# A transformer block on one core: another interleaving of two kinds of attention heads, a second evacuating engine for some of them, and query tiles loaded in the block before

## The chip, the core and the metric

The kernel runs on 1 core of one Trainium2 chip. A core has a matrix engine (TensorE, PE in the profile, with its weight loads shown as PEld), VectorE (DVE), ScalarE (ACT), GpSimd (POOL) and SyncE (SP), each with an instruction queue of its own that runs in order; they wait for each other by semaphores. The metric is device microseconds (us) of one execution: 2512.83 us as the median of 3 runs (2512.7 to 2515.2).

## What is computed

One layer over 1024 tokens of width 1024, all in float32:

```python
mod = silu(c) @ w_ada + b_ada                       # six vectors: sh1, sc1, gt1, sh2, sc2, gt2
h   = rms_norm(x, g_norm1) * (1 + sc1) + sh1
mix = hybrid_mixer(h)       # 8 latent heads: softmax(q k^T) v, q and k 96 wide, v 64 wide
                            # 4 differential heads: (softmax(q1 k1^T) - lam softmax(q2 k2^T)) v, v 128 wide,
                            #   rms-normed per head; both side by side @ w_out
x = x + gt1 * mix
h = rms_norm(x, g_norm2) * (1 + sc2) + sh2
y = moe_ffn(h)              # top 4 of 32 experts, clamped SwiGLU
out = rms_norm(x + gt2 * y, g_final)
```

A query sees the keys of its own chunk of 64 tokens and of all earlier ones.

## The kernel before

The program has two blocks, and a barrier between them. The first projects the eight token tiles of 128 rows one after the other (up to 392 us) and writes each tile's turned queries to two scratch tensors in device memory, `q_scr` (latent heads) and `dq_scr` (differential heads). The second does attention with the output projection and the routing, then the experts (from about 914 us) and the final norm.

Attention runs over five *supers*: token tiles (3), (4, 2), (5, 1), (6, 0), (7). Tile t needs t+1 key blocks, so each super but the first has 8 blocks in all, the first 4. In a super each of 12 *units* is one head: latent heads L0 to L7 (`u` 0 to 7) and differential heads D0 to D3 (`u` 8 to 11). `attention_plan` writes a list of steps that all engines walk in the same order, each doing its part:

- S: TensorE computes the scores into half of the four `scores` banks (lines 1150 latent, 1163 both halves of a differential head at once, which needs all earlier exponentials done); VectorE masks and takes the row maxima (1506, 1508); ScalarE takes the exponential (1382), one of four buffers.
- W (differential only): VectorE combines the two halves with lambda (1517 to 1523); `s_mixw` tells TensorE.
- T: TensorE turns the probabilities, 4 blocks to a group, alternately into banks 4 and 5 (1176); a group waits until the group two before it is evacuated. VectorE evacuates bank 4 (1538), ScalarE bank 5 (1394).
- PV: TensorE multiplies by the values into bank 6 (1188, 1191); VectorE scales and stores (1547).
- The *tail* of a tile of the super before, in pieces between the units: `sq` and `headnorm` (VectorE and GpSimd), `oT` (turn the output, 1128), `mix0` and `mix1` (output projection, 1214, VectorE 1586), `norm` (1592), `xT` (1128), `router` (1226), `rank` (1236), `slots` (VectorE 1622 to 1629, then GpSimd's scatter).
- `gate` (TensorE 1231, VectorE 1607 and 1610) once, in super 0: it spreads gt1 over the partitions, and GpSimd then scales `w_out` by it (1039).

VectorE and ScalarE take each step where the list has it. In every super the order is D0 L0 D1 L1 D2 L2 D3 L3 L4 L5 L6 L7, T stands before the PV of the unit before, and scores run one or two units ahead. SyncE loads the queries of super s (lines 966, 967) after it has stored the tiles of super s-1 (958, 960).

Of the kernel before, what the change touches and what calls it, by code (L numbers as in the profile page):

```python
# [112 lines left out]
UNITS = (HM, 0, HM + 1, 1, HM + 2, 2, HM + 3, 3, 4, 5, 6, 7)  # L113
ITEMS = [(u, half) for u in UNITS for half in range(1 if u < HM else 2)]


def item(s, u):

    return len(ITEMS) * s + ITEMS.index((u, 0))


def unit_number(s, u):

    return len(UNITS) * s + UNITS.index(u)


def unit_of(n):

    s, r = divmod(n, len(ITEMS))
    return s, ITEMS[r][0]  # L130


def opens_pair(n):

    return ITEMS[n % len(ITEMS)][0] >= HM and ITEMS[n % len(ITEMS)][1] == 0


def attention_plan():

    units = [(s, u) for s in range(NS) for u in UNITS]  # L140
    alone = ((1, "oT"), (3, "mix0"), (4, "mix1"), (6, "norm"), (7, "xT"), (8, "router"), (9, "rank"), (11, "slots"))
# [3 lines left out]
    heads = ((8, "sq", 0), (9, "headnorm", 0), (9, "sq", 1), (10, "headnorm", 1))  # L145
# [23 lines left out]
    for n, (s, u) in enumerate(units):  # L169
        last = item(s, u) + (0 if u < HM else 1)  # L170
        while scored <= last:
            put("S", scored // 16, scored)
            scored += 1
        if not n:
            put("W", s, u)
        while scored < 16 * NS and scored + opens_pair(scored) <= last + 2:
            put("S", scored // 16, scored)
            scored += 1
        put("T", s, u)
        if n:  # L180
# [7 lines left out]
        for when, kind, part in heads:  # L188
            if when == at and part < len(SUPERS[s]):
                put(kind, ORDER.index(SUPERS[s][part]), 0)  # L190
# [11 lines left out]
    return steps  # L202


def hybrid_block(nc, x, c, positions, w_ada, b_ada, g_norm1, w_in, g_q_norm, w_uq, g_kv_norm, w_ukv,
# [17 lines left out]
    with ExitStack() as ctx:  # L223
# [134 lines left out]

        names = ("pKV pQ pDQ pDK pDV tKV tQ up0 up1 uq0 uq1 tDQ tDK tK0 tK1 tN0 tN1 "
# [13 lines left out]
        with nc.Block() as block:  # L373
# [42 lines left out]
            def _(pool):  # L416
# [23 lines left out]
                def root(count, col):  # L440
                    pool.wait_ge(s_var, count)
                    pool.tensor_tensor(st1[:, col:col + 1], st1[:, col:col + 1], mhalf[:, 0:1], ALU.pow).then_inc(s_rstd, 1)

                root(1, 3)
                with pool.Fori(0, NT) as t:
                    root(t * 3 + 2, 4)
                    root(t * 3 + 3, 5)
                    root(t * 3 + 4, 3)

# [182 lines left out]
            def _(v):  # L632
# [165 lines left out]
        at = work  # L798
        wout, at = carve(arena, at, KD, D)
        pbuf, at = carve(arena, at, 4, D)  # L800
        pT, at = carve(arena, at, 2, KD, P)
        qTb, at = carve(arena, at, 4, HM, P)
        dqTb, at = carve(arena, at, 4, HD, P)
        oT, at = carve(arena, at, KD, P)
        xb, at = carve(arena, at, 2, D)
        xh, at = carve(arena, at, D)
        h2T, at = carve(arena, at, KD, P)
        wr, at = carve(arena, at, KD, NE)
        br, at = carve(arena, at, NE)
        nmax, at = carve(arena, at, 16)  # L810
        sums, at = carve(arena, at, 16)
        inv, at = carve(arena, at, 8)
        fac, at = carve(arena, at, 8)
        st2, at = carve(arena, at, 16)
        lg, at = carve(arena, at, NE)
        v8, at = carve(arena, at, 8)
        i8, at = carve(arena, at, 8)
        i8f, at = carve(arena, at, TOPK)
        hot, at = carve(arena, at, TOPK, NE)
        chosen, at = carve(arena, at, NE)  # L820
        earlier, at = carve(arena, at, NE)
        slot_f, at = carve(arena, at, NE)
        w4, at = carve(arena, at, 8)
        s4f, at = carve(arena, at, TOPK)
        slots, at = carve(arena, at, 2, TOPK)
        entry, at = carve(arena, at, 2, TOPK, 2)
        sq, at = carve(arena, at, HD, P)
        assert at <= route_at, (at, route_at)
        o_sb, at = carve(arena, ARENA - 4 * D, 2, 2, D)
        assert 4 * D <= (NW - in_kv) * SLOT  # L830
        i8 = i8.bitcast(U32)
        slots = slots.bitcast(I32)
        entry_i, entry_f = entry.bitcast(I32), entry
# [4 lines left out]
         s_st, s_var2, s_rstd2, s_v2, s_top, s_ew, s_chosen, s_slot, s_cnt) = map(sem, (  # L838
             "s_w2 s_scores s_max s_exp s_mixw s_T s_ev4 s_ev5 s_pv s_oev s_on s_m7 s_m7ev s_xh "
             "s_st s_var2 s_rstd2 s_v2 s_top s_ew s_chosen s_slot s_cnt").split())  # L840
        s_q = [sem("s_q0"), sem("s_q1")]
# [25 lines left out]
        def queries(s):  # L867

            return sum(32 * len(SUPERS[q]) for q in range(s % 2, s + 1, 2))
# [78 lines left out]
        with nc.Block() as block:  # L948
            @block.sync
            def _(sp):  # L950
# [11 lines left out]
                for s in range(NS):  # L962
                    if s >= 2:
                        sp.wait_ge(s_scores, 16 * (s - 1))
                    for part, t, _, _ in parts_of(s):
                        sp.dma_start(qTb[0:QK, s % 2 * 2 + part].rearrange("p h n -> p (h n)"), q_scr[t, 0:QK]).then_inc(s_q[s % 2], 16)
                        sp.dma_start(dqTb[:, s % 2 * 2 + part].rearrange("p h n -> p (h n)"), dq_scr[t]).then_inc(s_q[s % 2], 16)
# [147 lines left out]
            def _(pe):  # L1115
# [21 lines left out]
                for kind, i, u, g0 in steps:  # L1137
                    if kind == "S":
                        n = u
                        _, u = unit_of(n)  # L1140
                        if n % 16 == 0:
                            pe.wait_ge(s_q[i % 2], queries(i))
# [54 lines left out]
                    elif kind == "oTm":  # L1197
                        pe.wait_ge(s_oev, (HM + HD) * super_of(i) + UNITS.index(3) + 1)
# [173 lines left out]
            def _(act):  # L1372
                for kind, i, u, g0 in steps:
# [11 lines left out]
                    elif kind == "T":  # L1385
                        U = unit_number(i, u)
                        for g in range(g0, g0 + blocks_in(i) // 4):
                            if g % 2 == 0:
                                continue
                            k0 = 4 * (g - g0)  # L1390
                            act.wait_ge(s_T, g + 1)
                            if U >= 2:
                                act.wait_ge(s_pv, U - 1)
                            act.activation(pT[:, U % 2, k0:k0 + 4, :].rearrange("p k n -> p (k n)"), bank[5][:, :],
                                           ACT.Copy).then_inc(s_ev5, 1)
# [85 lines left out]
            def _(v):  # L1481
                link = Chain(v, s_v2, 0)
                link(v.memset(earlier, 0.0))
                v.scalar_tensor_tensor(a2, mods[:, 32:40], 1.0, cols[:, R_G2:R_G2 + KD], ALU.add, ALU.mult).then_inc(s_gt1, 1)

# [12 lines left out]
                for kind, i, u, g0 in steps:  # L1498
# [25 lines left out]
                    elif kind == "T":  # L1524
# [25 lines left out]
                    elif kind == "sq":  # L1550

                        v.wait_ge(s_oev, (HM + HD) * super_of(i) + UNITS.index(HM + HD - 1) + 1)
# [51 lines left out]
                    elif kind == "gate":  # L1604
                        if i == 0:
                            for k in range(KD):
                                v.tensor_scalar(o_sb[:, 1, 0, k * P:(k + 1) * P], ident, mods[:, 16 + k:17 + k], None,
                                                ALU.mult).then_inc(s_gt1, 1)
# [161 lines left out]
```

## Time and profile before

| what | us |
|---|---|
| median of 3 runs | 2512.83 |
| the profiled execution's own time | 2514.09 |
| its span, first to last instruction | 2512.3 |
| first block, to TensorE's last matmul in it | 392 |
| attention, first scores to first expert | 402 to 914 |
| TensorE busy in the span | 2355.2 (94%) |
| VectorE, ScalarE, GpSimd busy | 921.3, 479.5, 242.5 |

Busy time of matmuls is modelled and takes in their overlap, so a stage is better read by where TensorE waits and by the distance from one start to the next. The clock column is the granted share of TensorE's full 2.4 GHz: 0.5 is 1.2 GHz.

### The profile page before, as it was taken

To read this page: it belongs to the slowest core of one execution; us is meant where nothing else is said; L and a number is where in the kernel's file an instruction comes from. 1 tells how busy PE (TensorE), PEld (TensorE's weight loads), DVE (VectorE), ACT (ScalarE), POOL (GpSimd) and SP (SyncE) were. 2 spreads that over 40 slices of the span, in tenths; PEclk is the share of its full clock that TensorE was granted. 3 is DMA by queue.
4 is the path that set the end of the run, shared out by engine and by line. 5 is a ranking of instruction groups with operands and counts; after the bars stand their busy time and mean duration, and the time that the engine had idled before them with its cause. 6 is when DMAs were issued, how large, how long until landed. Compare 5 with 4: busy or idle time off the path is not lost.

```text
span 2512.3 us, 32543 instructions
## 1 busy us (share of the span) xinstructions
PE 2355.2 (94%) x12232; PEld 1702.0 (68%) x12232; DVE 921.3 (37%) x2479; ACT 479.5 (19%) x1218; POOL 242.5 (10%) x276
## 2 busy tenths in 40 slices
PE   6999996889899869999999999999999999999993
PEld 3555553565665559999999999999954444444441
DVE  4555554674765432222222222222222222222222
ACT  1121212343333111111111111111111111111112
POOL 0000001110110110000100101111010101000001
PEclk9999998899999979999999999999999999999997
DMA  9222224010110078667777788788899999999984
GB/s 363 82 79 74 73 79 136 1 47 35 38 62 26 18 260 297 238 234 245 256 258 255 257 269 280 267 280 289 294 335 355 356 350 362 353 354 352 357 302 150
DMA packets 276419, 547.52 MB, mean 218 GB/s; under 512 B 11518, under 2 KB 45908, under 8 KB 274364
## 3 DMA queue, kind: packets, MB, share of 16 engines
q1 hardware_dynamic: 261888, 507.48, 56.9%
q0 software_dynamic: 13104, 37.64, 6.3%
q8 instruction: 89, 1.46, 0.2%
q10 hardware_dynamic: 1292, 0.57, 0.1%
q14 instruction: 46, 0.38, 0.0%
HBM read 506.48 MB, written 39.17 MB: 217 GB/s over the span
## 4 chain that ended last, share of the span: by engine, by line
PE 62%; DMA 1%; issue 0%; POOL 0%; DVE 0%; SPq 0%; POOLq 0%; DVEq 0%
PE scores L1280 23%; PE scores L1321 16%; PE bank L1298 11%; PE bank L1341 8%; PE scores L1253 2%; PE bank L1264 1%; PE bank L1312 1%; DMA arena<-in_g_final_dram 0%; DMA x_acc<-arena 0%; POOL arena L1112 0%; DVE arena L1742 0%; DMA arena<-x_hat,arena 0%; SPq L1024 0%; POOLq L849 0%; DVEq L948 0%
## 5 line engine op out<-in xcount | busy, mean ns | idle before, releaser
L1280 PE MATMUL scores<-arena 128*128 128x136 f32 (+10 forms) x4352 | 573.9, 293 | 0.0
L1280 PEld LDWEIGHTS scores<-arena 128*128 128x128 f32 x4352 | 570.3, 196 | 0.0
L1321 PE MATMUL scores<-arena 128*128 128x512 f32 x960 | 420.5, 592 | 0.0
L1321 PEld LDWEIGHTS scores<-arena 128*128 128x128 f32 x960 | 179.2, 189 | 215.8 <-issue 215.8
L1298 PE MATMUL bank<-arena 128*128 128x136 f32 (+10 forms) x2176 | 291.4, 292 | 0.0
L1298 PEld LDWEIGHTS bank<-arena 128*128 128x128 f32 x2176 | 285.1, 189 | 0.0
L1341 PE MATMUL bank<-arena 128*128 128x512 f32 x480 | 213.7, 593 | 0.0
L1707 DVE TENSOR_SCALAR arena<-scores,arena 128x136 f32<-128x136 f32 (+10 forms) x136 | 51.2, 376 | 405.0 <-PE scores L1280 405.0
L497 PE MATMUL scores<-arena 128*128 128x512 f32 (+2 forms) x512 | 185.9, 524 | 3.8 <-ACT arena L564 3.8
L1441 ACT ACTIVATE arena<-arena 128x136 f32<-128x136 f32 (+10 forms) x136 | 45.0, 331 | 583.3 <-DVE arena L1707 583.3
L497 PEld LDWEIGHTS scores<-arena 128*128 128x128 f32 x512 | 97.5, 192 | 86.5 <-issue 57.7
L1341 PEld LDWEIGHTS bank<-arena 128*128 128x128 f32 x480 | 87.7, 190 | 93.5 <-issue 90.2
L1677 DVE TENSOR_TENSOR arena<-scores,arena 128x512 f32<-128x512 f32 x60 | 41.5, 692 | 298.6 <-PE scores L1321 298.6
L1720 DVE TENSOR_SCALAR arena<-bank,arena 128x136 f32<-128x136 f32 (+10 forms) x136 | 59.3, 436 | 248.7 <-PE bank L1298 248.7
L1382 ACT ACTIVATE arena<-scores,arena 128x512 f32<-128x512 f32 (+7 forms) x128 | 93.9, 737 | 227.9 <-DVE arena L1508 227.6
L1069 POOL DMA_INDIRECT x_acc<-arena x49 | 76.9, 1569 | 570.3 <-issue 471.9
L1062 POOL DMA_INDIRECT arena<-x_hat,arena x50 | 48.6, 972 | 847.5 <-PE scores L1253 831.4
L1424 ACT ACTIVATE arena<-scores,arena 128x128 f32<-128x128 f32 (+11 forms) x264 | 101.6, 470 | 122.4 <-PE scores L1253 122.4
L1214 PE MATMUL bank<-arena 128*128 128x512 f32 x256 | 119.1, 617 | 4.2 <-DVE arena L1586 2.4
L1456 ACT ACTIVATE arena<-arena 128x256 f32<-128x256 f32 x60 | 25.0, 417 | 499.3 <-DVE arena L1679 499.3
L1508 DVE TENSOR_REDUCE arena<-scores 128x1 f32<-128x512 f32 (+7 forms) x128 | 97.0, 758 | 4.4
L1214 PEld LDWEIGHTS bank<-arena 128*128 128x128 f32 x256 | 48.6, 196 | 62.3 <-issue 55.0
(264 smaller groups left out, 2193.5 us busy)
## 6 DMA issues: line engine op xcount, KB each, us to landing
arena<-in_w_gate_up_dram SPq DMA_DIRECT2D x128, 2048.0 KB, 9.0
arena<-in_w_down_dram SPq DMA_DIRECT2D x64, 2048.0 KB, 9.0
arena<-in_w_ada_dram SPq DMA_DIRECT2D x33, 512.0 KB, 3.8
arena<-in_b_gate_up_dram SPq DMA_DIRECT2D x15, 1024.0 KB, 9.8
arena<-in_x_dram SPq DMA_DIRECT2D x17, 512.0 KB, 3.8
arena<-in_w_ada_dram SPq DMA_DIRECT2D x4, 2048.0 KB, 18.6
arena<-in_b_down_dram SPq DMA_DIRECT2D x15, 512.0 KB, 12.5
arena<-in_w_in_dram SPq DMA_DIRECT2D x3, 2048.0 KB, 21.6
```

The costliest lines, as they stand in the source:

```text
L497: m = pe.matmul(bank[b][:, 0:n], hT[:, k, :], win[:, k, lo:lo + n], start=(k == 0), stop=(k == KD - 1))
L1069: pool.indirect_dma_start(x_acc, bass.IndirectOffsetOnAxis(ap=idx[0:rows_, at_, b, 0:1], axis=0), y[0:rows_, b, :], None, compute_op=ALU.a ...
L1214: m = pe.matmul(b[:, :], oT[:, k, :], wout[:, k, h * 512:(h + 1) * 512], start=(k == chunks[0]), stop=(k == chunks[-1]))
L1280: m = pe.matmul(bank[j % 4][:, half * 256:half * 256 + n], w_slot[j // JP][:, k, lo:lo + 255:2], xT[:, k, 0:n], start=(k == 0), stop=(k == ...
L1298: m = pe.matmul(bank[4 + m_ % 2][:, 0:n], w_slot[NJ + m_ // MP][:, k, lo:lo + P], actT[:, k, 0:n], start=(k == 0), stop=(k == KD - 1))
L1321: m = pe.matmul(bank[q][:, :], xT[:, k, 0:P], w_slot[q][:, k, :], start=(k == 0), stop=(k == KD - 1))
L1341: m = pe.matmul(bank[4 + q][:, :], actT[:, k, 0:P], w_slot[NJ + q][:, k, :], start=(k == 0), stop=(k == KD - 1))
L1382: m = act.activation(exps_of(n, b0 * P, (b0 + kb) * P), scores_of(n, b0 * P, (b0 + kb) * P), ACT.Exp, bias=nmax[:, c_:c_ + 1], scale=1.0, ...
L1424: m = act.activation(xT[:, k, 0:n], bank[g][:, kk * CAP:kk * CAP + n], ACT.Identity, bias=sh2[:, k:k + 1], scale=a2[:, k:k + 1])
L1508: m = v.tensor_reduce(nmax[:, c_:c_ + 1], scores_of(n, b0 * P, hi), AX_X, ALU.max, negate=True)
L1707: v.tensor_scalar(gate_t[:, 0:n], b[:, 0:n], bc[:, 0, j:j + 1], LIMIT, ALU.add, ALU.min).then_inc(s_gate, 1)
L1720: v.tensor_scalar(yT[:, m_, 0:n], bank[4 + m_ % 2][:, 0:n], bc[:, 2, m_:m_ + 1], gt2[:, m_:m_ + 1], ALU.add, ALU.mult).then_inc(s_yev, 1)
```

## The change

1. Supers 0 to 3 take the units in another order, `SPREAD`: D0 L0 L1 D1 L2 L3 D2 L4 L5 D3 L6 L7. Super 4 keeps the old one (`LAST`).
2. Before a differential unit's T stands the PV of the unit before; before a latent unit's T nothing (T first, then PV, as it was).
3. `sq` and `headnorm` of a super's tiles move to the end of it and the first three units of the next (`late`), except in super 4. A lone tile's `oT` comes one unit later.
4. VectorE and ScalarE walk `vector_plan(steps)`: the pieces of a tail are held back until the next T, PV or turn, so S and W in between go first.
5. ScalarE evacuates both banks of a differential unit's T, VectorE none of them.
6. The queries of super 0 are loaded in the first block, by GpSimd's queue, once that block's last use of the memory beneath them is over. The eight small products that `gate` begins with (line 1607) are made when the second block starts.

```diff
-UNITS = (HM, 0, HM + 1, 1, HM + 2, 2, HM + 3, 3, 4, 5, 6, 7)
+SPREAD = (HM, 0, 1, HM + 1, 2, 3, HM + 2, 4, 5, HM + 3, 6, 7)
+LAST = (HM, 0, HM + 1, 1, HM + 2, 2, HM + 3, 3, 4, 5, 6, 7)
+def units_of(s):
+    return LAST if s == NS - 1 else SPREAD
...
-    alone = ((1, "oT"), (3, "mix0"), ...
+    alone = ((2, "oT"), (3, "mix0"), ...
-    heads = ((8, "sq", 0), (9, "headnorm", 0), (9, "sq", 1), (10, "headnorm", 1))
+    heads = ((8, "sq", 0), (9, "headnorm", 0))
+    late = ((11, 0, "sq", 0), (0, 1, "headnorm", 0), (1, 1, "sq", 1), (2, 1, "headnorm", 1))
...
+        if n and u >= HM:
+            put("PV", *units[n - 1])
         put("T", s, u)
-        if n:
+        if n and u < HM:
             put("PV", *units[n - 1])
...
+TAILS = ("gate", *MIXES, "norm", "router", "rank", "slots", "sq", "headnorm")
+BANKED = ("gate", *MIXES, "router", "rank")
+def vector_plan(steps):
+    plan, held = [], []
+    for step in steps:
+        if step[0] in TAILS:
+            if step[0] in BANKED and any(kind in BANKED for kind, *_ in held):
+                plan += held
+                held = []
+            held.append(step)
+            continue
+        if step[0] in ("T", "PV", *TURNS):
+            plan += held
+            held = []
+        plan.append(step)
+    return plan + held
...
 # GpSimd, end of the first block
+                pool.wait_ge(ev["up1"], now(NT - 1))
+                pool.wait_ge(ev["uq1"], now(NT - 1))
+                pool.wait_ge(ev["stored"], now(SUPERS[0][0]))
+                for part, t, _, _ in parts_of(0):
+                    pool.dma_start(qTb[0:QK, part]..., q_scr[t, 0:QK]).then_inc(s_qf, 16)
+                    pool.dma_start(dqTb[:, part]..., dq_scr[t]).then_inc(s_qf, 16)
...
 # TensorE
-                        if n % 16 == 0:
+                        if n == 0:
+                            pe.wait_ge(s_qf, 32 * len(SUPERS[0]))
+                        elif n % 16 == 0:
                             pe.wait_ge(s_q[i % 2], queries(i))
...
 # ScalarE, step T
-                            if g % 2 == 0:
+                            if g % 2 == 0 and u < HM:
                                 continue
-                            act.activation(pT[...], bank[5][:, :], ACT.Copy).then_inc(s_ev5, 1)
+                            act.activation(pT[...], bank[PTB[g % 2]][:, :], ACT.Copy).then_inc((s_ev4, s_ev5)[g % 2], 1)
...
 # VectorE, step T
-                            if g % 2:
+                            if g % 2 or u >= HM:
                                 continue
```

TensorE's order at the start of super 2, from the scores of D0 (line 1163) on. 1176 turns, 1188 and 1191 are PV of a latent and a differential unit, 1150 latent scores:

```order
L1163 MATMUL scores<-arena 128x512 x2
L1163 MATMUL scores<-arena 128x256 x4
L1176 MATMUL bank<-arena 128x128 x8
L1188 MATMUL bank<-arena 128x64 x8
L1150 MATMUL scores<-arena 128x512
L1150 MATMUL scores<-arena 128x256 x2
L1176 MATMUL bank<-arena 128x128 x8
L1188 MATMUL bank<-arena 128x64 x8
L1163 MATMUL scores<-arena 128x512 x2
L1163 MATMUL scores<-arena 128x256 x4
```

and in the changed kernel, where 1216 is a differential unit's scores, 1203 a latent one's, 1229 the turns, 1241 and 1244 the PVs and 1179 a turn of a tail:

```order
L1216 MATMUL scores<-arena 128x256 x4
L1229 MATMUL bank<-arena 128x128 x8
L1241 MATMUL bank<-arena 128x64 x8
L1203 MATMUL scores<-arena 128x512
L1203 MATMUL scores<-arena 128x256 x2
L1203 MATMUL scores<-arena 128x512
L1203 MATMUL scores<-arena 128x256 x2
L1241 MATMUL bank<-arena 128x64 x8
L1229 MATMUL bank<-arena 128x128 x16
L1244 MATMUL bank<-arena 128x128 x8
L1179 MATMUL bank<-arena 128x128 x8
L1216 MATMUL scores<-arena 128x512 x2
```

Two latent scores now follow the differential ones instead of one. The PV of the unit before has moved ahead of D0's turns, and D0's eight turns and L0's eight (the row with x16) stand side by side with nothing between.

ScalarE's order at the same place, from the four exponentials of D0 (two halves, two tiles; 1382 are exponentials, 1394 evacuations):

```order
L1382 ACTIVATE arena<-scores,arena 128x768
L1382 ACTIVATE arena<-scores,arena 128x256
L1382 ACTIVATE arena<-scores,arena 128x768
L1382 ACTIVATE arena<-scores,arena 128x256
L1394 ACTIVATE arena<-bank 128x512
L1382 ACTIVATE arena<-scores,arena 128x768
L1382 ACTIVATE arena<-scores,arena 128x256
L1394 ACTIVATE arena<-bank 128x512
```

and changed (1435 exponentials, 1447 evacuations):

```order
L1435 ACTIVATE arena<-scores,arena 128x768
L1435 ACTIVATE arena<-scores,arena 128x256
L1447 ACTIVATE arena<-bank 128x512
L1435 ACTIVATE arena<-scores,arena 128x768
L1435 ACTIVATE arena<-scores,arena 128x256
L1435 ACTIVATE arena<-scores,arena 128x768
L1435 ACTIVATE arena<-scores,arena 128x256
L1447 ACTIVATE arena<-bank 128x512 x3
```

The evacuations of D0 (the first two of the x3; the third is half of L0) now stand behind the exponentials of two latent units. Before, one of them stood behind one latent unit's exponential and the other was VectorE's.

## Rows read from the trace of the kernel before

**Rows 1.** the profile page, share of the chain that ended last, by engine
```profile
PE 62%; DMA 1%; issue 0%; POOL 0%; DVE 0%; SPq 0%; POOLq 0%; DVEq 0%
```

**Rows 2.** windows per super: length, busy us (x) per engine, PE clock, DMA, GB/s
```profile
402.27:455.47 53.20, 38.10 (x161) 23.36 (x161) 34.61 (x84) 14.88 (x37) 19.98 (x9) 0.79 0.35 114
455.47:539.86 84.39, 77.92 (x432) 54.12 (x431) 54.04 (x146) 33.28 (x88) 2.52 (x3) 0.92 0.11 35
539.86:645.54 105.68, 95.13 (x521) 66.65 (x520) 64.24 (x179) 37.34 (x100) 11.31 (x13) 0.97 0.14 43
645.54:747.87 102.33, 91.98 (x522) 64.30 (x521) 64.53 (x183) 37.35 (x100) 11.02 (x12) 1.00 0.11 38
```

**Rows 3.** timeline, change of blocks: start, us, line, [idle before <-releaser]
```profile
390.97 1.08 PE L557 MATMUL scores<-arena 128*96 128x128 f32 x8 [0.48 <-DVE arena L654]
396.77 0.09 DVE L1483 MEMSET arena<- 128x32 f32 x1 [4.06 <-PEq L373]
402.27 2.08 PE L1163 MATMUL scores<-arena 64*128 64x512 f32 x4 [10.21 <-DMA arena<-dq_scr]
...
425.05 2.01 PE L1231 MATMUL bank<-arena 128*128 128x512 f32 x2 [4.15 <-DVE arena L1607]
```

**Rows 4.** timeline, all engines, super 2, from D0 to D1
```profile
539.86 2.00 PE L1163 MATMUL scores<-arena 64*128 64x512 f32 x12
545.16 1.99 PE L1150 MATMUL scores<-arena 96*128 96x512 f32 x6 [0.55 <-ACT arena L1382]
546.68 0.59 ACT L1394 ACTIVATE arena<-bank 128x512 f32<-128x512 f32 x1
548.75 1.09 PE L1176 MATMUL bank<-arena 128*128 128x128 f32 x8 [1.60 <-DVE arena L1520]
550.08 0.11 DVE L1506 MEMSET scores<- 64x64 f32 x1
551.79 0.90 ACT L1382 ACTIVATE arena<-scores,arena 128x768 f32<-128x768 f32 x1 [4.52 <-DVE arena L1508]
553.29 2.00 PE L1163 MATMUL scores<-arena 64*128 64x512 f32 x12 [1.72 <-ACT arena L1382]
```

**Rows 5.** timeline, TensorE, two stretches without a wait
```profile
525.68 1.90 PE L1150 MATMUL scores<-arena 96*128 96x512 f32 x6
530.02 1.92 PE L1226 MATMUL bank<-arena 128*128 128x32 f32 x16
...
678.30 2.00 PE L1163 MATMUL scores<-arena 64*128 64x512 f32 x12
682.95 7.04 PE L1214 MATMUL bank<-arena 128*128 128x512 f32 x16
689.82 1.89 PE L1150 MATMUL scores<-arena 96*128 96x512 f32 x6
```

**Rows 6.** timeline, VectorE and GpSimd, tile 3's heads
```profile
422.47 0.75 DVE L1520 SCALAR_TENSOR_TENSOR arena<-arena 128x512 f32<-128x512 f32 x1
431.80 9.72 POOL L1039 TENSOR_TENSOR arena<-arena 128x1024 f32<-128x1024 f32 x4 [34.76 <-DVE arena L1610]
436.51 2.79 DVE L1520 SCALAR_TENSOR_TENSOR arena<-arena 128x512 f32<-128x512 f32 x1
```

**Rows 7.** timeline, TensorE, super 4
```profile
840.14 0.41 PE L1128 MATMUL bank<-arena 128*128 128x128 f32 x2 [3.10 <-DVE arena L1570]
840.38 2.45 PE L1150 MATMUL scores<-arena 96*128 96x512 f32 x4
```

**Rows 8.** timeline, and DMA issues (KB, us to landing) of 628 to 650 us
```profile
630.07 0.76 DVE L1592 TENSOR_SCALAR arena<-arena 128x1024 f32<-128x1024 f32 x1
635.31 0.43 SPq L967 DMA_DIRECT2D arena<-dq_scr  x1
...
arena<-dq_scr SPq DMA_DIRECT2D x2, 256.0 KB, 7.1
```

**Rows 9.** the instructions of line 1058, GpSimd's direct DMAs
```profile
DMA to landing us min/median/max: 2.2/6.9/10.5
```

More of the change, by code:

```diff
@@ L110, in turned, with items_of @@
     return (2, 3) if kind == "oT" and i == NT - 1 else tuple(range(KD))
-UNITS = (HM, 0, HM + 1, 1, HM + 2, 2, HM + 3, 3, 4, 5, 6, 7)
-ITEMS = [(u, half) for u in UNITS for half in range(1 if u < HM else 2)]
+SPREAD = (HM, 0, 1, HM + 1, 2, 3, HM + 2, 4, 5, HM + 3, 6, 7)
+LAST = (HM, 0, HM + 1, 1, HM + 2, 2, HM + 3, 3, 4, 5, 6, 7)
+NU, NI = HM + HD, HM + 2 * HD
+def units_of(s):
+    return LAST if s == NS - 1 else SPREAD
+def items_of(s):
+    return [(u, half) for u in units_of(s) for half in range(1 if u < HM else 2)]
 def item(s, u):
-    return len(ITEMS) * s + ITEMS.index((u, 0))
+    return NI * s + items_of(s).index((u, 0))
 def unit_number(s, u):
-    return len(UNITS) * s + UNITS.index(u)
+    return NU * s + units_of(s).index(u)
 def unit_of(n):
-    s, r = divmod(n, len(ITEMS))
-    return s, ITEMS[r][0]
+    s, r = divmod(n, NI)
+    return s, items_of(s)[r][0]
 def opens_pair(n):
-    return ITEMS[n % len(ITEMS)][0] >= HM and ITEMS[n % len(ITEMS)][1] == 0
+    u, half = items_of(n // NI)[n % NI]
+    return u >= HM and half == 0
 def attention_plan():
-    units = [(s, u) for s in range(NS) for u in UNITS]
-    alone = ((1, "oT"), (3, "mix0"), (4, "mix1"), (6, "norm"), (7, "xT"), (8, "router"), (9, "rank"), (11, "slots"))
+    units = [(s, u) for s in range(NS) for u in units_of(s)]
+    alone = ((2, "oT"), (3, "mix0"), (4, "mix1"), (6, "norm"), (7, "xT"), (8, "router"), (9, "rank"), (11, "slots"))
     first = ((1, "oT"), (2, "mix0"), (3, "mix1"), (4, "norm"), (5, "xT"), (6, "router"), (7, "rank"), (8, "slots"))
@@ L187, in attention_plan @@
         at = n % (HM + HD)
-        for when, kind, part in heads:
-            if when == at and part < len(SUPERS[s]):
-                put(kind, ORDER.index(SUPERS[s][part]), 0)
+        if s == NS - 1:
+            for when, kind, part in heads:
+                if when == at:
+                    put(kind, ORDER.index(SUPERS[s][part]), 0)
+        for when, back, kind, part in late:
+            if when == at and s >= back and s - back < NS - 1 and part < len(SUPERS[s - back]):
+                put(kind, ORDER.index(SUPERS[s - back][part]), 0)
         if n in (3, 4):
@@ L448, in _ @@
                     root(t * 3 + 4, 3)
+                pool.wait_ge(ev["up1"], now(NT - 1))
+                pool.wait_ge(ev["uq1"], now(NT - 1))
+                pool.wait_ge(ev["stored"], now(SUPERS[0][0]))
+                for part, t, _, _ in parts_of(0):
+                    pool.dma_start(qTb[0:QK, part].rearrange("p h n -> p (h n)"), q_scr[t, 0:QK]).then_inc(s_qf, 16)
+                    pool.dma_start(dqTb[:, part].rearrange("p h n -> p (h n)"), dq_scr[t]).then_inc(s_qf, 16)
             @block.tensor
@@ L867, in queries @@
         def queries(s):
-            return sum(32 * len(SUPERS[q]) for q in range(s % 2, s + 1, 2))
+            return sum(32 * len(SUPERS[q]) for q in range(s % 2, s + 1, 2) if q)
         def o_of(j):
@@ L1484, in _ @@
                 v.scalar_tensor_tensor(a2, mods[:, 32:40], 1.0, cols[:, R_G2:R_G2 + KD], ALU.add, ALU.mult).then_inc(s_gt1, 1)
+                for k in range(KD):
+                    v.tensor_scalar(o_sb[:, 1, 0, k * P:(k + 1) * P], ident, mods[:, 16 + k:17 + k], None, ALU.mult).then_inc(s_gt1, 1)
                 def mean(out, ss, n, eps):
```

102 lines of the change are left out of this document (50 added, 52 removed).

## The prediction

> **What bounds the kernel now.** I read the page's chain first: 62% of it is TensorE [rows 1], so time goes only where TensorE waits or runs slowly. The change touches attention alone, and the experts start when it ends, so what it wins or loses there should arrive at the end whole. Then windows, one per super from the first scores of D0 to the next super's: 53.2, 84.4, 105.7 and 102.3 us for supers 0 to 3 [rows 2]. The reader is to see that in super 3 TensorE is busy 92.0 of 102.3 us at a clock of 1.00: some 10 us are waits. In super 0 it is 38.1 of 53.2 at 0.79. Then timelines, for which wait ends last. At the change of blocks TensorE ends at 392.05, the other engines enter the second block at 396.77, and the first scores start at 402.27, on a query load [rows 3]. Inside a super, the stretch from D0 to D1 without a tail [rows 4] takes 13.4 us: latent scores wait 0.55 for an exponential, D0's turns 1.60 for the combination, D1's scores 1.72 for L0's exponential. It is a latency chain, VectorE's maxima, ScalarE's exponential, VectorE's combination, the next maxima, with TensorE's work too short to cover it.
>
> **TensorE's work.** A latent unit costs 530.02 - 525.68 = 4.34 us, a differential one 682.95 - 678.30 = 4.65, half an output projection 689.82 - 682.95 = 6.87 [rows 5]. So a differential and a latent unit are 9.0, a differential and two latent ones 13.3. A tail is 2 x 6.87, and some 4.3 of turns, router and rank: 18.0, an estimate from the spacing in the same stretches. Super 3 is then 4 x 4.65 + 8 x 4.34 + 36 = 89.3 of work in 102.3.
>
> **The new cycle, worked through from one differential scoring to the next, nothing of a tail in it.** Take D's scores at 0. By [rows 4] D's turns may start at 8.9 (548.75 - 539.86), when the combination is done. VectorE then takes the maxima of two latent units instead of one, each 1.7 (550.08 to the exponential's start at 551.79): from 9.0 to 12.4. The exponential of the second is over 1.5 later (551.79 to 553.29), at 13.9. Only now comes ScalarE to D's banks, since both evacuations stand behind both exponentials in its order: 0.59 each, 14.5 and 15.1. TensorE has by then done its scores, the PV before and D's turns, at 11.6; the next latent unit's turns need the banks, so it stands from 11.6 to 14.5. Half of these turns wait for the second bank: done 15.6. D's PV takes 1.8: next scores at 17.4. So 17.4 us for three units with 13.3 of work. Before it was 13.4 for two with 9.0. The hole per cycle stays about 4, but there are four cycles in a super and no block of four latent units behind them; without tails both orders would cost the same (4 x 13.4 + 4 x 4.34 = 71.0 against 69.6). What decides is where the tail's matmuls fall. Three places are open in a cycle. Work between PV and latent scores (B) hides behind the combination only up to 0.8 us by itself, then shifts the chain, but it leaves a hole of about 1.3 in the place of 2.9. Work between D's turns and the next turns (C) falls into the 2.9 hole. Work between D's PV and the next scores (A) hides nothing.
>
> **Super by super**, from the order that the list gives:
> - Supers 2 and 3: cycle 1 has only a turn in A, 17.4 + 0.9 = 18.3. Cycle 2 has one half projection in B and one in C: 13.3 + 14.9 + 0.4 = 28.6. Cycle 3 likewise, with a turn and a router: 30.5. Cycle 4 has a turn in B and a router in C: 17.9. Sum 95.3. Against its own starts super 3 shows busy 92.0 where I count 89.3; I carry these 2.7 over: 98.0. Gain 7.7 and 4.3.
> - Super 1 has one tail: 17.4, 28.7 (one half projection in C, one in A), 18.3, 17.4 = 81.8, with 2 carried over 83.8: gain 0.6.
> - Super 0, with half as many blocks, never has work enough. Its cycle is the chain above with maxima and exponentials about half as long: an estimate of 9.5 us at full clock, and 12 at half, where the turns, scores and PVs on it double. Four cycles at 10.8, the gate's second half 1.1, and GpSimd's scaling of `w_out`: one combination there took 2.79 us where it took 0.75 before, beside GpSimd's products, four of which take 9.72 [rows 6]. Two combinations fall into its 19 us now, about 5 us with their small forerunner. Sum 49 to 51. The gate's first wait of 4.15 [rows 3] goes, as its products are made at the block's start, while TensorE has its first scores to do. Gain 3, between -3 and 8.
> - The queries: TensorE may start at about 397.1 instead of 402.27. GpSimd issues the two loads after the last up-projection, at about 389. The trace has no such load on this queue; its direct DMAs land in 2.2 to 10.5 us [rows 9], so between 392 and 400.5. At the median they are there before 397. Gain 5.2, at worst 1.7.
> - Super 4 keeps its order. PV now stands before D's turns, which fills a wait for the combination, but the next scores still wait for the latent exponential. Two tiles' `sq` and `headnorm` are added to VectorE there. Gain 0.5, between -2 and 2.
>
> Sum: 5.2 + 3 + 0.6 + 7.7 + 4.3 + 0.5 = 21.3.
>
> **What the clock takes back.** After a wait of 3.10 us in super 4 the scores behind it took 2.45 us [rows 7] where latent scores take 1.89 [rows 5], and the clock of super 1 is 0.92 where TensorE stood often [rows 2]. My sum runs at full clock. The full hole of 2.9 stays in four cycles of supers 1 to 3. I take a fall in about every third, at some 3 us each as the work behind the hole doubles, 4 us in all (0 to 12). That leaves 17: 2514.1 - 17 = 2497, and as the median lies 1.3 below the profiled execution, 2496.
>
> A second price of the new order: a tile's `norm` came at 630.07, the queries of the next super were issued to the end at 635.31 and took 7.1 us to land [rows 8], 12.3 after the norm. Before, they were needed at 645.54, with 3 us to spare. Now `norm` stands behind D3's maxima, 6 us after its scores, and the next super begins 17.9 after these. That just meets: 0 to 1 us in super 3, within the sum's rounding.
>
> **The rivals.**
> - *The clock holds and the chains overlap better* (22 in 100). For it: super 2 kept 0.97 with waits of 1.60 and 1.72 us in it, super 3 1.00 [rows 2, 4]; against it: my holes are longer. Then the 4 us are not lost and super 0 gives up to 8: 2514.1 - 26 - 1.3 = 2487.
> - *Only the start is won* (16). The tails' VectorE pieces, held back behind the maxima, push bank 7 and the scaling of PV, and each of the eight cycles of supers 2 and 3 costs 1.5 more than I count. Then the 12 there go, and with 2 for the clock 7 stay: 2514.1 - 7 - 1.3 = 2506. For it: VectorE is busy 64.5 of 102.3 us there and would be more densely loaded; against it: per cycle its own work is 12 us in 18 to 30.
> - *Slower: the holes pull the clock down for whole cycles* (7). Eight to ten matmul groups, then a hole, four cycles in each super: in the seven cycles with little of a tail the work of 13.3 us would run at half clock and add 9 us each. From the third such cycle on the gain is gone; with four, 2514.1 - 21 + 36 = 2529, 2528 as a median. Super 0 before is what speaks for it: 0.79 with waits all over it [rows 2]; against it, that supers 2 and 3 kept 0.97 and 1.00 with three waits between two differential scores [rows 4].
> - *No difference* (7): the start gains its 5 and the holes take it.
> The Trainium skill ("TensorE: Matmul & The Clock Gate", "A second HAM failure mode: psum-queue depth-cycling") tells of a kernel in which short idle stretches between groups, as banks are cycled, make the clock swing between its two levels. By that rule the slower rival is the likelier; supers 2 and 3 do exactly this and held 0.97 and 1.00, so the trace bears it out only for super 0 and the start of super 1.
>
> **How the numbers follow.** My own case has 48 in 100, from 2491 to 2501. The range of 8 in 10 takes in the first rival, most of the second and the bounds of the start: 2483 to 2509. What this kernel's measurement can tell from no change is about 0.2%, 5 us. Faster by more: 48 + 21 + 15 = 84; within: 8; slower: 8.
>
> **What would show it.** The first scores at about 397; if they wait on a DMA until after 400, that step is wrong. A stretch of 17 to 18 us from D0 to D1 in supers 1 to 3, with the wait ahead of the latent turns (1229) released by ScalarE's evacuation (1447), near 2.9: that is the heart of it. Supers 2 and 3 near 98 each, super 1 near 84. Granted clock of supers 1 to 3 at 0.95 or more; 0.85 would be the slower rival. No wait of D0's scores on `q_scr` or `dq_scr` over 1 us. The experts' part unchanged at its length. It would be wrong if the wait ahead of D's scores, not ahead of the turns, stayed the large one, or if super 0 grew.

## The result, and the profile after

| | before | changed |
|---|---|---|
| median of 8 runs each, us | 2515.14 | 2525.84 |
| lowest to highest | 2512.70 to 2515.63 | 2521.28 to 2531.68 |
| the profiled execution's own time | 2514.09 | 2531.34 |
| supers 0 to 3, us | 53.20, 84.39, 105.68, 102.33 | 49.42, 95.64, 107.59, 109.19 |

The ratio is 1.0044, 95% interval 1.0030 to 1.0057: slower by 11 us. The forecast, 2496, was 17 faster, and its range ended at 2509. The changed kernel's runs fall into two groups, near 2521.4 and from 2528.7 up; the profiled one is of the upper, so the two profiles lie 17 us apart where the medians lie 11.

Windows per super of the changed kernel, with columns as in [rows 2]:

```profile
397.45:446.87 49.42, 37.51 (x160) 23.36 (x160) 32.65 (x80) 15.85 (x39) 19.27 (x10) 0.78 0.42 136
446.87:542.51 95.64, 83.44 (x431) 58.46 (x431) 50.48 (x139) 35.33 (x92) 1.59 (x2) 0.86 0.10 31
542.51:650.10 107.59, 97.87 (x522) 70.69 (x521) 61.19 (x175) 39.40 (x104) 11.46 (x12) 0.92 0.13 42
650.10:759.29 109.19, 98.05 (x521) 69.49 (x521) 61.67 (x179) 39.40 (x104) 11.76 (x12) 0.92 0.11 36
```

The last column but two says most. Super 3 had a clock of 1.00 and has 0.92; super 1 fell from 0.92 to 0.86. TensorE's busy time rose from 91.98 to 98.05 us in super 3 for the same matmuls. Summing one minus the clock over windows of 1 us, supers 1 to 3 lost 10.2 us to it before and lose 31.0 now; a part of that falls into idle time, where it costs nothing. Their length went from 292.4 to 312.4: TensorE's busy time grew by 14.3 for the same matmuls, its idle time by 5.7 (27.4 to 33.1). Each of these is one execution; experiment A1 shows how far two traces of the same steps can differ.

The start, on the timeline:

```profile
390.01 0.72 POOL L534 DMA_DIRECT2D arena<-q_scr  x1 [17.62 <-PE bank L623]
390.72 0.60 POOL L535 DMA_DIRECT2D arena<-dq_scr  x1
397.45 2.08 PE L1216 MATMUL scores<-arena 64*128 64x512 f32 x4 [4.81 <-PEq L454]
```

The loads are issued at 390 and nothing waits for them: the first scores now follow the barrier (454), at 397.45, where they waited for a load until 402.27 [rows 3]. The wait of 4.15 ahead of the gate is gone too, and no later super waits for its queries.

What TensorE waits for from 396 to 900 us (total, times, longest):

```profile
PE bank L1179 <- DVE arena L1593: 15.7, 10, 3.2
PE bank L1229 <- ACT arena L1447: 14.0, 5, 4.4
```

and the line of the kernel before (400 to 900 us) that answers to the first:

```profile
PE bank L1128 <- DVE arena L1538: 10.4, 9, 1.6
```

The two lines of the changed kernel lead its list. Turns (1229) stand behind ScalarE's evacuation (1447), which is the hole that the prediction named. But its longest is 4.4, not 2.9. Above it stand the turns of a tail (1179) behind VectorE's copy of bank 4 (1593), up to 3.2; before, that wait had a total of 10.4 and was never over 1.6. Here is each of the two in super 3 (start, us, engine, line, count, and in brackets the idle time before it and what ended it). First cycle 1, TensorE, ScalarE and VectorE:

```profile
660.70 1.04 PE L1229 MATMUL bank<-arena 128*128 128x128 f32 x8
666.00 1.94 PE L1229 MATMUL bank<-arena 128*128 128x128 f32 x8 [4.26 <-ACT arena L1447]
667.74 3.62 PE L1244 MATMUL bank<-arena 128*128 128x128 f32 x16
...
662.24 1.01 ACT L1435 ACTIVATE arena<-scores,arena 128x896 f32<-128x896 f32 x1 [4.72 <-DVE arena L1563]
663.92 1.01 ACT L1435 ACTIVATE arena<-scores,arena 128x896 f32<-128x896 f32 x1 [0.24 <-DVE arena L1563]
665.26 1.08 ACT L1447 ACTIVATE arena<-bank 128x512 f32<-128x512 f32 x2
...
655.47 0.15 DVE L1667 RECIPROCAL arena<-arena 128x1 f32<-128x1 f32 x1
657.43 0.17 DVE L1680 CAST arena<-arena 128x4 int32<-128x4 f32 x1
657.70 0.69 DVE L1593 COPY arena<-bank 128x512 f32<-128x512 f32 x1
658.95 1.41 DVE L1575 SCALAR_TENSOR_TENSOR arena<-arena 128x896 f32<-128x896 f32 x2
660.67 1.09 DVE L1563 TENSOR_REDUCE arena<-scores 128x1 f32<-128x896 f32 x1
```

D0's scores were at 650.10, so D0's turns are done 11.6 later, as predicted. The two latent exponentials start 1.7 apart, and the evacuation comes behind both, as predicted. But the maxima begin 10.4 after the scores and not 9.0, since nine instructions of the held `rank` and `slots` (1667 to 1680, 2.1 us) stand ahead of the copy and the combination (1575). So the turns start at 15.9, not 14.5. Behind the hole everything runs at half speed: turns 1.94 against 1.04, PV 3.62 against 1.95.

Then cycle 4:

```profile
741.93 0.29 DVE L1563 TENSOR_REDUCE arena<-scores 128x1 f32<-128x128 f32 x1
742.13 0.15 DVE L1667 RECIPROCAL arena<-arena 128x1 f32<-128x1 f32 x1
743.00 0.75 DVE L1647 TENSOR_SCALAR arena<-arena 128x1024 f32<-128x1024 f32 x1
743.86 0.69 DVE L1593 COPY arena<-bank 128x512 f32<-128x512 f32 x1
...
744.70 1.94 PE L1179 MATMUL bank<-arena 128*128 128x128 f32 x8 [3.17 <-DVE arena L1593]
746.43 5.55 PE L1203 MATMUL scores<-arena 96*128 96x512 f32 x12
```

This is the second hole, at the place that the prediction called B. The turn of `xT` needs bank 4; the copy that frees it stands behind the maxima of both halves of D3, and behind held pieces (742.13 to 743.86). The scores behind it take 5.55 instead of 3.62. The clock on windows of cycle 1, with the columns of [rows 2]:

```profile
655.00:661.00 6.00, 5.60 (x31) 4.10 (x32) 5.47 (x22) 2.28 (x7) 2.75 (x2) 1.00 0.01 2
661.00:667.00 6.00, 1.74 (x12) 1.53 (x11) 4.84 (x12) 3.87 (x10) 2.96 (x3) 0.83 0.01 1
667.00:672.00 5.00, 5.00 (x26) 5.00 (x25) 1.65 (x5) 0.60 (x1) 0.00 (x0) 0.52 0.00 0
672.00:678.00 6.00, 6.00 (x44) 4.49 (x43) 5.35 (x16) 2.65 (x9) 1.01 (x1) 1.00 0.01 3
```

Full speed, a hole, 1.2 GHz right behind it, full speed again. There are eleven such falls in supers 1 to 3, each costing 1.7 or 3.4 us (the first, of 3.4, begins in super 0 and has 2.0 in super 1); before there were four, of 1.7, 5.1, 1.7 and 1.7. The Trainium skill ("TensorE: Matmul & The Clock Gate", "A second HAM failure mode: psum-queue depth-cycling") tells of short idle stretches between groups that make the clock swing; this trace agrees, with eleven falls and 31.0 us.

### The profile page after: what moved, and what is told of

The parts are those of the page before. It is cut to its first block, busy times and chain, and to the rows that moved or that the text cites. A ratio compares the mean times of both kernels' runs of the same rounds, so it can differ in the third digit from the quotient of the medians.

```text
span 2529.3 us, 32538 instructions
## 1 busy us (share of the span) xinstructions
PE 2372.0 (94%) x12232; PEld 1717.6 (68%) x12232; DVE 909.6 (36%) x2461; ACT 488.4 (19%) x1236; POOL 244.7 (10%) x278
## 4 chain that ended last, share of the span: by engine, by line
PE 62%; DMA 1%; issue 0%; POOL 0%; DVE 0%; SPq 0%; POOLq 0%; DVEq 0%
PE scores L1333 22%; PE scores L1374 16%; PE bank L1351 11%; PE bank L1394 8%; PE scores L1306 2%; PE bank L1317 1%; PE bank L1365 1%; DMA arena<-in_g_final_dram 0%; DMA x_acc<-arena 0%; POOL arena L1163 0%; DVE arena L1793 0%; DMA arena<-x_hat,arena 0%; SPq L1075 0%; POOLq L899 0%; DVEq L998 0%
```

## The experiments

The theory: the path runs through the in-order queues of ScalarE and VectorE. What frees bank 4 or 5 stands behind work for later units; the holes so made cost their own length and the clock behind them. The first rival: it matters which engine evacuates. The second: the holes are harmless, only the clock costs. All ratios are against runs of before on the same chip; "us" is the ratio times 2515. One ratio is known to some 3 us.

**A1, the start alone.** Units in the old order, old heads, old PV, nothing held, one bank per engine; part 6 stays.

> The kernel before with part 6 of the change alone: the queries of super 0 loaded from the first block and the gate's eight products made early; order, steps and evacuations as before. If the start is worth what the two traces show (first scores at 397.5 instead of 402.3, gate wait gone), about 2508, 5 to 9 us under the kernel before. If the early loads or products cost something elsewhere, 2513 or more.

Measured 0.9961 [0.9949, 0.9973], −9.8 us: more than the 5.2 priced for the queries. First scores came at 395.57, super 0 took 48.07. The start is worth 10 us by itself, so the rest of the change costs 21.

This trace shows something else too. From super 1 on its list of steps is the one of before, and so are TensorE's waits: in supers 1 to 3 the turns of a tail wait 7.8 us behind VectorE's copy, in seven places, where before they waited 8.4 in seven. Yet it had nine falls of the clock there, which cost 20.5 us, where before had four and 10.2, and supers 1 to 3 took 300.2 instead of 292.4. D0's turns in super 3, in this trace and in that of before:

```profile
646.50 1.97 PE L1230 MATMUL bank<-arena 128*128 128x128 f32 x8 [1.57 <-DVE arena L1576]
...
655.34 1.09 PE L1176 MATMUL bank<-arena 128*128 128x128 f32 x8 [1.60 <-DVE arena L1520]
```

The same wait, then half speed in one and full speed in the other. So the same steps can bring twice the falls, and in one trace supers 1 to 3 can be 8 us longer for nothing that was changed in them. Lengths and clocks of single traces are to be read with that in mind; what a part is worth is told by the ratios.

**B1, which engine evacuates** (the change without part 5):

```diff
-                            if g % 2 == 0 and u < HM:      # ScalarE
+                            if g % 2 == 0:
...
-                            if g % 2 or u >= HM:           # VectorE
+                            if g % 2:
```

> The changed kernel with part 5 undone: VectorE takes bank 4 of a differential unit's turns again, ScalarE bank 5. Theory (both evacuations behind two exponentials make the hole of 2.8 to 4.4 us ahead of the latent turns, and the clock falls behind it): the first half of the turns starts about 1 us earlier, the hole splits into two under 2 us, fewer falls of the clock, 2512 to 2518. Rival (the interleaving makes the chain whatever engine evacuates): within 3 us of the changed kernel, 2523 or more.

Measured 1.0036 [1.0025, 1.0047], no different from the change. The wait only has another name:

```profile
PE bank L1179 <- DVE arena L1593: 17.4, 11, 3.2
PE bank L1229 <- DVE arena L1593: 16.7, 5, 4.6
```

VectorE's copy stands behind both latent maxima just as ScalarE's stood behind both exponentials. So with pieces held the engine is not the point; the place in its queue may be.

**C1, the place in the queue.** The changed kernel, but ScalarE takes D's two evacuations between the two latent exponentials.

```diff
+def scalar_plan(steps):                  # a differential T goes ahead of the second
+    ...                                  # of the two latent S that stand before it
+                step = plan.pop(at)
+                plan.insert(back, step)
-                for kind, i, u, g0 in vector_plan(steps):
+                for kind, i, u, g0 in scalar_plan(vector_plan(steps)):
```

> The changed kernel, but ScalarE evacuates a differential unit's two banks between the exponentials of the two latent units behind it, not after both. Theory: the banks come free 1.5 us earlier, the hole is about 1.3 instead of 2.8 to 4.4, the cycle without tail about 16 us, the clock of supers 1 to 3 at 0.95 or more: 2505 to 2512. Rival (the interleaving's chain): the second exponential is late by as much, the wait moves ahead of the differential scores, 2520 or more.

Measured 0.9984 [0.9968, 1.0000]: 15 us better than the change, from nothing but this move. Its runs fall into two groups as well, near 2505.8 and 2516, each some 15 us under its counterpart of the change; the trace is of the lower group, that of the change of the upper. The same cycle 1 of super 3, with D0's scores at 631.00:

```profile
645.21 1.62 PE L1244 MATMUL bank<-arena 128*128 128x128 f32 x8 [2.57 <-ACT arena L1462]
646.65 3.13 PE L1259 MATMUL bank<-arena 128*128 128x128 f32 x16
...
643.13 1.01 ACT L1450 ACTIVATE arena<-scores,arena 128x896 f32<-128x896 f32 x1 [4.71 <-DVE arena L1578]
644.47 1.08 ACT L1462 ACTIVATE arena<-bank 128x512 f32<-128x512 f32 x2
645.42 1.03 ACT L1450 ACTIVATE arena<-scores,arena 128x896 f32<-128x896 f32 x1
```

The hole is 4.26 − 2.57 = 1.69 shorter, which is one latent exponential (662.24 to 663.92 above). So the place of the evacuation in ScalarE's queue is shown to be a cause. The cycle went from 22.4 to 19.6, and in the traces the clock lost 15.2 us in supers 1 to 3 instead of 31.0; how much of the 15 came by way of the clock the run can't say. The copy ahead of 1179 (here 1194 and 1608) still cost 15.7, up to 3.2.

**D1, only the clock?** The changed kernel, with idle matmuls in the holes to hold the clock up: six of 256 columns each ahead of latent turns that follow a differential unit's (place C, five times in supers 1 to 3), into a free half of the scores banks. Four more were meant for the turns of a tail at B, but the edit asks for a latent unit's PV right ahead of them, and there the list has a W in between, so none was placed.

```diff
+                def keep_warm(n, count):
+                    pe.wait_ge(s_exp, n + 1)
+                    for _ in range(count):
+                        pe.matmul(scores_of(n, 0, 256), ident, arena[:, 0:256], start=True, stop=True)
```

> The changed kernel with matmuls whose results nobody reads in the holes: 6 of 256 columns ahead of latent turns that follow differential ones (four places in supers 1 to 3), 4 ahead of the turns of a tail that follow a latent PV, each once a wait is over that TensorE has there anyway. They remove no wait. Theory (the waits are bearable, the falls of the clock behind them are the loss): clock of supers 1 to 3 above 0.95 instead of 0.86 to 0.92, 10 to 18 us under the changed kernel, 2508 to 2516. Rival (the waits themselves are the loss): no faster than the changed kernel, 2526 or more.

Measured 1.0042 [1.0030, 1.0053]: no gain over the change. The clock was higher in the trace, 0.92, 0.95, 0.94 for 0.86, 0.92, 0.92 in supers 1 to 3, less than the 0.95 expected. TensorE in cycle 1 of super 3 shows why that paid little, and the last row (cycle 4) that nothing fills B (1191 is the filler, 1242 the turns, each idle matmul has two records):

```profile
656.15 1.04 PE L1242 MATMUL bank<-arena 128*128 128x128 f32 x8
659.18 4.54 PE L1191 MATMUL scores<-arena 128*128 128x256 f32 x12 [1.99 <-ACT arena L1448]
663.56 1.04 PE L1242 MATMUL bank<-arena 128*128 128x128 f32 x8
...
739.61 1.94 PE L1179 MATMUL bank<-arena 128*128 128x128 f32 x8 [3.18 <-DVE arena L1606]
```

The turns are at full speed again, but they start 7.4 after D0's turns where they started 5.3 after them: the filler must wait for a free half and then overran the hole by 2.1 us, against 2.8 saved behind it. Supers 1 to 3 took 306.3 instead of 312.4 in the profiles, super 0 took 51.3 instead of 49.4, and the medians are level. So this run doesn't show the clock as a cause apart from the holes: at C a filler buys it at about its price, and the holes at B were left as they were. Whether a filler at B would pay is untested.

**E1, the order alone undone** (D0 L0 D1 L1 ... with parts 2 to 6):

```diff
-SPREAD = (HM, 0, 1, HM + 1, 2, 3, HM + 2, 4, 5, HM + 3, 6, 7)
+SPREAD = (HM, 0, HM + 1, 1, HM + 2, 2, HM + 3, 3, 4, 5, 6, 7)
```

> The changed kernel with part 1 undone: the old order of units in every super, all else (PV before a differential unit's turns, late sq and headnorm, held pieces, ScalarE on both banks, early start) as changed. Theory (two latent units per differential one, evacuated by ScalarE behind both exponentials, is what makes cycles of 20 us): the loss goes, 2505 to 2512, near the kernel with the early start alone (2508). Rival (the held pieces or the other placing of PV cost it): still 2518 or more.

Measured 1.0053 [1.0036, 1.0069]: the old order with the other parts is no better. The long hole is gone from its waits, and others are there (total, times, longest):

```profile
PE bank L1179 <- DVE arena L1593: 12.7, 9, 1.9
PE bank L1179 <- ACT arena L1447: 10.2, 7, 2.5
PE bank L1267 <- DVE arena L1641: 7.4, 6, 1.9
```

The last is the output projection waiting for bank 7, whose emptying is among the held pieces. This pointed at part 4.

**F1, nothing held.** The change, with `vector_plan` giving back its list as it is:

```diff
 def vector_plan(steps):
+    return steps
```

> The changed kernel with part 4 undone: VectorE and ScalarE take the pieces of a tail where the list has them. If holding them back is what puts rank, norm and slots ahead of the copy that frees bank 4 (wait of 3.2 us ahead of the turns of xT, twice), then 3 to 8 us under the changed kernel, 2518 to 2523. If the holding helps as it is meant to, because pieces no longer stand ahead of the maxima, then slower than the changed kernel, 2528 to 2540.

Measured 1.0023 [1.0013, 1.0032], 5 us better than the change. The wait at B shrank, that at C grew (here 1180 and 1230):

```profile
PE bank L1230 <- ACT arena L1448: 19.8, 5, 5.6
PE bank L1180 <- DVE arena L1594: 10.9, 9, 1.6
```

Not held, the pieces of a tail stand behind the combination and ahead of the next maxima: `sq` took 1.6 there in cycle 1 of super 3, where the hole is 4.41.

**G1, the new order with little else** (parts 1, 3 and 6), and **H1**, the same with part 2:

> The changed kernel with parts 2, 4 and 5 undone: the new order of units, the late sq and headnorm and the early start remain; turns always ahead of the PV before, nothing held back, both engines evacuate. Theory (the interleaving itself makes the latency chain): 2518 or more, 10 us over the early start alone. Rival (it is one of the other parts): 2508 to 2512.

> g1_spread (2514.8: new order, late heads, early start) with part 2 added: PV ahead of a differential unit's turns. If part 2 costs (PV moved in front pushes the turns and their evacuation back), 2518 to 2524, and f1_nohold's loss is its; if ScalarE taking both banks costs, within 2 us of 2514.8.

Measured 0.9991 [0.9981, 1.0000] and 0.9994 [0.9982, 1.0005]. Against the start alone, order and late heads cost 7.5 us. Part 2 makes no difference here: the wait of 1230 behind 1594 is 4.1 in the one and 4.4 in the other at its longest. And H1 against F1 corrects what B1 said: with nothing held, both evacuations on ScalarE cost 7.3 us (longest wait 5.6 for 4.4), where with pieces held they cost 2.0, no more than the measurement's own uncertainty.

**C2, the evacuation between the exponentials (C1), and nothing held (F1):**

> ScalarE's two evacuations moved between the two latent exponentials, as in c1_mid (2510), and in addition nothing held back. If the held pieces cost what f1_nohold asks, 2503 to 2508, the best so far; if the holding helps, 2512 to 2525.

Measured 0.9949 [0.9932, 0.9965], 2501.89 as the median of 4 runs where before had 2516.91: 13 us faster than before, 24 faster than the change, the lowest median of all here. But the start alone had 0.9961, and the two intervals overlap. Its supers, in one trace:

```profile
395.78:440.17 44.39, 35.60 (x161) 22.60 (x161) 31.20 (x80) 15.64 (x39) 19.26 (x10) 0.80 0.46 152
440.17:525.09 84.92, 75.36 (x431) 53.88 (x431) 50.82 (x139) 35.12 (x92) 1.59 (x2) 0.94 0.11 35
525.09:631.17 106.08, 96.78 (x521) 69.56 (x520) 61.88 (x175) 39.29 (x104) 11.11 (x12) 0.94 0.13 43
631.17:734.18 103.01, 95.24 (x521) 67.27 (x520) 62.30 (x179) 39.29 (x104) 10.92 (x12) 0.95 0.11 38
```

The pair for cycle 4 above, D3's scores at 714.16:

```profile
720.56 2.19 PE L1195 MATMUL bank<-arena 128*128 128x128 f32 x8 [1.64 <-DVE arena L1609]
722.54 4.34 PE L1219 MATMUL scores<-arena 96*128 96x512 f32 x12
```

A wait of 1.64 where the change had 3.17: the difference, 1.53, is what the held pieces 1667 to 1670 and 1647 occupied. But note what it is not: supers 2 and 3, at 106.1 and 103.0, are no shorter than before. The gain over before is the start and super 0. No run here shows the new order to be worth anything over the early start alone.

**K1, nothing held in the old order** (parts 2, 3, 5 and 6):

> e1_order (2528.1: old order of units, all other parts) with nothing held back. If holding the pieces is what costs 20 us there against the early start alone, 2508 to 2513; if it is part 2 or ScalarE on both banks, still 2520 or more.

Measured 0.9966 [0.9952, 0.9980]. Holding (E1 against K1) costs 22 us in the old order; with the new one it costs 5 (F1 to the change), 11 with the evacuation split (H1 to B1), 9 with it between the exponentials (C2 to C1). It costs everywhere, though the 5 only just stands clear of the uncertainty. Why four times as much in the old order is not settled; the waits for bank 7 are one part of it. K1 also stands level with A1 (0.9961): parts 2, 3 and 5 together cost nothing in the old order. That points to the new order itself for the 7.5 us that G1 lost, but no run has parts 1 and 3 apart.

**M1, C2 with part 2 undone:**

> c2_midnohold (2501.9) with part 2 undone: turns ahead of the PV before. If part 2 fills TensorE's wait for the combination as I counted, slower than c2_midnohold by 3 to 8, 2505 to 2510; if it costs, 2496 to 2501.

Measured 0.9983 [0.9973, 0.9992]: PV ahead of D's turns is worth 8.5 us here, where it was worth nothing between G1 and H1. A part's worth depends on which wait ends last beside it.

**N1, C2 with VectorE's copy between the maxima of D's halves**, in the seven places where a turn of a tail follows:

```diff
+            if steps[to][0] in ("oT", "xT"):
+                plan[at - 1], plan[at] = plan[at], plan[at - 1]
```

> c2_midnohold (2501.9), and where the turns of a tail's oT or xT follow a latent PV, VectorE frees bank 4 between the maxima of the two halves of the differential unit, not after both. Theory (the seven waits of 1.6 us there, and the falls of the clock behind some of them, go, while the maxima come 0.7 late, hidden by the tail's matmuls): 2494 to 2500. Rival (the later maxima lengthen the chain by what the wait gives): 2500 to 2504.

Measured 1.0019 [1.0008, 1.0029], 18 us worse than without it, and outside both of the ranges expected. The theory, that the copy's place decides, fell here. TensorE and ScalarE in cycle 4:

```profile
725.46 0.63 PE L1208 MATMUL bank<-arena 128*128 128x128 f32 x4
729.02 1.11 PE L1208 MATMUL bank<-arena 128*128 128x128 f32 x4 [2.93 <-ACT arena L1476]
729.93 6.46 PE L1232 MATMUL scores<-arena 96*128 96x512 f32 x12
...
728.37 0.59 ACT L1476 ACTIVATE arena<-bank 128x512 f32<-128x512 f32 x1
```

Bank 4 is free at once, and half of the turns run; the other half needs bank 5, which ScalarE empties behind the exponentials of both halves. These now come later, since the copy stands ahead of the second maxima. Freeing one of the two banks early was worth nothing here. That the detour lengthens the chain is argued from these rows, not shown by a run of its own, and a good part of the loss sits in one place: in the two traces N1 was 8.6 us longer than C2 over supers 0 to 3 and 8.7 from there on, of which 6.9 in one cycle of super 4, where a wait of 2.17 was followed by half speed.

## Why the prediction was wrong, point by point

In us against before, along A1, G1, H1, F1 and the change: the start alone −9.8, then order and late heads +7.5, PV ahead of D's turns +0.8, both evacuations on ScalarE +7.3, holding +5.3: together +11.1. Along B1 instead of F1 the last two are holding +10.6 and ScalarE +2.0: the two parts overlap.

The steps that failed are the four terms of the sum for supers 1 to 4. In the two profiles, forecast gain and measured one: the queries 5.2 and 4.8, super 0 3 and 3.8, super 1 0.6 and −11.3, super 2 7.7 and −1.9, super 3 4.3 and −6.9, super 4 0.5 and −4.9. The gain of 12.6 in supers 1 to 3 asked for 279.8 us there. No kernel of the new order came near: the shortest traces had 293.0 (M1) and 294.0 (C2), the kernel before 292.4. So it was not only that the clock took a gain back; the gain was not there.

- **The start: right.** Forecast first scores 397.1 for 397.45, no wait on a load, the gate's wait gone. Super 0: forecast 49 to 51, measured 49.4, with two combinations beside GpSimd's products. By itself the start and super 0 gave 10, where 8.2 stood in the sum.
- **The hole: its mechanism right, its size not.** The wait of 1229 behind 1447 is there, in five places, and C1 shows that the exponential ahead of the evacuation is part of its cause: 1.69 of it. Forecast 2.9, measured 4.26. I took 2.9 from a chain with "nothing of a tail in it". VectorE's pieces of a tail, ahead of the combination when held and behind it when not, add 1.4 in the cycle measured above; two of the five holes are 4.3 and 4.4, others 2.2 and 2.8. My rival with held pieces priced this at 1.5 a cycle but put it on bank 7 and the scaling of PV, with 16 in 100.
- **Place B: wrong.** I wrote that work there leaves "a hole of about 1.3". I didn't follow who frees bank 4 for that work: the copy behind both maxima of D. It is 3.2 in two of the cycles. This wait's total went from 10.4 to 15.7. Even before it was there nine times, up to 1.6, and the sum has nothing for it.
- **The clock: a term mis-sized.** Four us, 0 to 12, stood in the sum; in the trace 20.8 more than before were lost. About half of that is what A1's trace, with the steps and waits of before, lost more than before, so the clock's share of the 11 us isn't known apart. I expected a fall at every third hole at 3 us; measured are eleven falls, at holes of 1.6 us too, and one (528 to 536, 3.4 us) with no idle time right before it. Two supers that kept 0.97 and 1.00 over waits of 1.7 in one trace were no proof that waits of 3 and 4 would be harmless, nor even that those of 1.7 are: in A1 half speed came behind them. [Rows 7] showed such a fall, and I gave it a small weight.
- **Cycle lengths.** Forecast for supers 2 and 3: 18.3, 28.6, 30.5, 17.9. Measured in super 3: 22.4, 29.3, 35.0, 22.5. Cycle 1 is the later start of the turns (1.4) and half speed behind them (2.7). Cycle 2, where full projections cover all, was within 0.8. Cycle 4 is place B and the clock. Cycle 3 took 34.2 to 36.9 in supers 2 and 3 of every kernel of the new order, held or not, the best one too. In super 3 its turns of `xT` start so:

```profile
708.19 0.63 PE L1179 MATMUL bank<-arena 128*128 128x128 f32 x4 [1.64 <-DVE arena L1593]
```

With 0.45 more for the second bank that is 2.1 of waiting, and the fall behind it cost 1.7: 3.8 of the 4.5 missing. The kernel before waited 1.59 and 0.45 at the same turns (from 702.83); my count put nothing for it.
- **Super 4 and what follows** was 4.9 longer, not 0.5 shorter: 2.2 up to the last `oT`, then four matmuls at half speed (3.68 for 1.99) and 1.0 from there to the experts, 0.6 of it on a load. These themselves are unchanged, 1599.1 against 1598.4.
- **The slower rival** said 2528 and had 7 in 100. Holes that pull the clock down are in the traces, but not for whole cycles at 9 us each: the falls cost 1.7 or 3.4, and in supers 1 to 3 they came to 31.0 where the rival took 36. That its time fits is partly luck, since it took these 36 from a gain of 21 of which only the start's 10 was there.

Open: what order and late heads cost apart; why holding costs so much more in the old order; when a wait brings a fall at all, as the same wait did and didn't, and when one of 1.7 or of 3.4; how much of the loss is the clock's; and whether the two groups of runs differ by more than the number of such falls.

## What to carry to other kernels

When a chain of engines is reordered, write for each bank or buffer who frees it and what stands ahead of that instruction in its own queue, tails included: here one exponential ahead of an evacuation was worth 15 us, and the choice of the engine 2 to 7. Price a new wait of 2 to 4 us on TensorE at its length plus up to about as much again behind it, even where one trace shows shorter waits that left the clock alone; take a second trace before trusting it. Measure the parts of a bundled change apart: this one held a gain of 10 us and a loss of 21.

## What the hardware did that I had not expected

- A fall of the clock that lay whole in supers 1 to 3 cost 1.7, 3.4 or 5.1 us and nothing between, in all fourteen traces (11 falls in supers 1 to 3 of the change, 8 in the best one).
- The same steps with the same waits lost 10.2 us to the clock in one trace and 20.5 in another (before and A1).
- More full-speed time is not more speed: with the filler super 1 had a clock of 0.92 instead of 0.86, and the median was the same.
- The same kernel measured 2521.3 and 2531.7, in two groups and with a clock of 0.967 and 0.963 over the span; before lay between 2512.7 and 2515.6 beside it, and between 2511.6 and 2521.8 beside the experiments.
